# A norm spread over the last output products of a feed-forward block

## The diff under test

The first tile is turned in two lots of four parts, before products 10 and 14. Its eight splits, which stood together before product 10, stand one before each of products 11 to 17, and one behind them. The mean is separated from the normalisations: those of tiles 1 to 3 stand one before each of products 15, 16 and 17, and that of tile 4 behind the products. All splits of tiles 1 to 4 come after the products, with the mean of the last group after four of them and its normalisations after six. ScalarE squares tiles 4 to 7 between the scales of tile 0, and tile 8 before the scales of tiles 1 to 4. GpSimd's order stays.

```diff
                     if after is not None:
-                        for t in range(5):
+                        for t in range(4):
                             square(t)
                         for n in range(KB):
                             scale_and_shift(n)
-                        for n in range(KB):
-                            scale_and_shift(KB + n)
                             if n % 2 == 1:
-                                square(5 + n // 2)
-                        for n in range(KB):
-                            scale_and_shift(2 * KB + n)
+                                square(4 + n // 2)
+                        square(NT - 1)
+                        for n in range(KB, 3 * KB):
+                            scale_and_shift(n)
...
-                            if last and after is not None and m == 10:
-                                turn_tokens(0)
+                            if last and after is not None and m in (10, 14):
+                                turn_tokens(0, 0 if m == 10 else 4, 4)
...
                             if last and after is not None:
                                 if m == 6:
+                                    mean(0)
                                     normalise(0)
-                                elif m == 10:
-                                    for n in range(KB):
-                                        split_parts(n)
                                 elif m == 14:
-                                    normalise(1)
-                                elif m == 16:
-                                    for n in range(3):
-                                        split_parts(KB + n)
+                                    mean(1)
+                                elif m > 14:
+                                    normalise(m - 14)
+                                if m > 10:
+                                    split_parts(m - 11)
...
+                    def normalise(t):
+                        dve.wait_ge(powed, 1 if t == 0 else (2 if t < 5 else 3))
+                        dve.wait_ge(kept[t], 16)
+                        nc.vector.tensor_scalar(self.x[:, t], self.x[:, t], rstd[:, t:t + 1], None, ALU.mult).then_inc(normed, 1)
...
                     if after is not None:
-                        for n in range(3, KB):
+                        normalise(4)
+                        split_parts(KB - 1)
+                        for n in range(4):
                             split_parts(KB + n)
-                        normalise(2)
-                        for n in range(KB):
-                            split_parts(2 * KB + n)
+                        mean(2)
+                        for n in range(4, 6):
+                            split_parts(KB + n)
+                        for t in range(5, NT):
+                            normalise(t)
+                        for n in range(KB + 6, 3 * KB):
+                            split_parts(n)
```

More of the change, by code:

```diff
@@ L1103, in body, with turn_tokens @@
                             mm.then_inc(y_sum, 1)
-                    def turn_tokens(i):
+                    def turn_tokens(i, first_k, n_k):
                         t0, cnt = groups[i]
                         pe.wait_ge(normed, t0 + cnt)
-                        for k in range(KB):
+                        for k in range(first_k, first_k + n_k):
                             n = i * KB + k
@@ L1118, in _ @@
                     if after is not None:
-                        turn_tokens(1)
-                        turn_tokens(2)
+                        turn_tokens(1, 0, KB)
+                        turn_tokens(2, 0, KB)
                 @block.vector
@@ L1154, in body, with mean @@
                                                     ALU.mult).then_inc(y_read, 1)
-                    def normalise(i):
+                    def mean(i):
                         t0, cnt = groups[i]
```

## The computation

```python
def rms_norm(x, g):
    xf = x.astype(F32)
    y = xf * lax.rsqrt(jnp.mean(xf * xf, axis=-1, keepdims=True) + EPS)
    return (y * g.astype(F32)).astype(x.dtype)
...
def trunk_layer(x, cond, li, P, rope, ctx):
    ...
    h = rms_norm(x, P['norm1'][li]) * (1 + sc1) + sh1
    if li % 2 == 0:
        mo, new_ctx = even_mixer(h, li, P, rope, ctx)
    else:
        mo, new_ctx = odd_mixer(h, li, P, rope, ctx)
    x = x + g1 * mo
    h = rms_norm(x, P['norm2'][li]) * (1 + sc2) + sh2
    x = x + g2 * swiglu(h, P['w_ffn_in'][li], P['w_ffn_out'][li])
    return x, new_ctx
```

## The kernel as it stood

| what | value |
|---|---|
| median of three runs | 3788.87 us (3785.09 to 3792.27) |
| the profiled execution, its time and its span | 3784.86 us, span 3783.1 us |
| TensorE, VectorE, ScalarE, GpSimd busy | 3328.2, 2014.2, 1153.3, 1808.8 us |
| gate multiplications (L1153), x396 | 692 ns each |
| additions to `x` (L1032), x396 | 1294 ns each |
| squares (L999), x9, and their accumulator reads, median | 1056 and 187 ns |
| transposes of the last group wait for the normalised tile | 12.5 us |
| first matmul of the next projection | at 2062.07 us |

### Its profile

One profiled execution on the slowest core, in us unless ns is written; L12 is line 12 of the kernel. 1 busy time (PEld: TensorE's weight loads), 2 busy tenths in 40 slices (PEclk: granted clock), 3 DMA queues, 4 the chain that ended last, 5 costly groups with the idle time before them and its releaser, 6 DMA issues. The chain is left out here.

```text
span 3783.1 us, 51534 instructions
## 1 busy us (share of the span) xinstructions
PE 3328.2 (88%) x17312; PEld 2900.9 (77%) x17312; DVE 2014.2 (53%) x3608; ACT 1153.3 (30%) x2671; POOL 1808.8 (48%) x1686
## 2 busy tenths in 40 slices
PE   6989877477788999999996967888889899999998
PEld 3778646366678999999995746777768899999998
DVE  3789836677743333233325767888874233333233
ACT  4111124466633101111103117888873211101110
POOL 0621116365612455446533627888860354455445
PEclk8999989599999999999997978999999999999999
DMA  5168840300021111110102121000010111101111
GB/s 194 56 241 288 287 151 24 102 16 15 7 95 56 45 34 50 44 39 33 55 11 95 59 83 28 17 17 17 11 74 21 67 40 49 45 33 50 44 39 50
DMA packets 141403, 254.04 MB, mean 67 GB/s; under 512 B 65784, under 2 KB 81432, under 8 KB 137664
## 3 DMA queue, kind: packets, MB, share of 16 engines
q1 hardware_dynamic: 141200, 252.39, 19.6%
q10 hardware_dynamic: 80, 0.08, 0.0%
HBM read 208.30 MB, written 44.91 MB: 67 GB/s over the span
## 5 line engine op out<-in xcount | busy, mean ns | idle before, releaser
L1032 POOL TENSOR_TENSOR x<-x,ff_gated 128x512 f32<-128x512 f32 x396 | 512.1, 1294 | 341.0 <-DVE ff_gated L1153 318.4
L1026 POOL TENSOR_TENSOR ff_lo<-ff_raw,ff_hi 128x1024 fp32r<-128x1024 f32 x132 | 328.9, 2499 | 521.0 <-ACT ff_hi L966 521.0
L1153 DVE TENSOR_TENSOR ff_gated<-ff_y_banks,gate_tokens 128x512 f32<-128x512 f32 x396 | 273.6, 692 | 410.6 <-PE ff_y_banks L1102 410.6
L966 ACT ACTIVATE ff_hi<-ff_raw 128x1024 fp32r<-128x1024 f32 x132 | 137.9, 1060 | 1116.9 <-PE ff_y_banks L1102 720.5
L1131 DVE TENSOR_TENSOR ff_silu<-ff_silu,ff_up_banks 128x384 f32<-128x384 f32 x132 | 72.6, 550 | 719.4 <-PE ff_up_banks L1071 719.4
L1067 PE MATMUL ff_gate_banks<-tokens_hi,ff_hi 128*128 128x384 f32 x1056 | 355.0, 336 | 15.0 <-POOL ff_lo L1026 15.0
L1068 PE MATMUL ff_gate_banks<-tokens_lo,ff_hi 128*128 128x384 f32 x1056 | 354.6, 336 | 0.0
L1068 PE MATMUL ff_up_banks<-tokens_lo,ff_hi 128*128 128x384 f32 x1056 | 353.2, 334 | 0.0
L1067 PE MATMUL ff_up_banks<-tokens_hi,ff_hi 128*128 128x384 f32 x1056 | 352.9, 334 | 0.0
L780 PE MATMUL tile_sum<-w_hi,tokens_hi 128*128 128x512 f32 x720 | 288.8, 401 | 49.9 <-DVE w_lo L811 19.0
L1100 PE MATMUL ff_y_banks<-ff_hi,ff_hidden_hi 128*128 128x512 f32 x792 | 312.7, 395 | 14.1 <-DVE ff_hidden_lo L1135 9.1
(11 more groups left out here) (289 smaller groups left out, 7639.6 us busy)
## 6 DMA issues: line engine op xcount, KB each, us to landing
ff_raw<-in_w_ffn SPq DMA_DIRECT2D x132, 512.0 KB, 3.2
mod_unit<-in_w_mod SPq DMA_DIRECT2D x80, 512.0 KB, 5.6
scratch_mixer_in<-tile_out SPq DMA_DIRECT2D x90, 256.0 KB, 2.3
w_raw<-in_w_in_even SPq DMA_DIRECT2D x14, 1024.0 KB, 9.0
scratch_mod_acc<-qk_work SPq DMA_DIRECT2D x20, 512.0 KB, 6.5
mod_acc_back<-scratch_mod_acc SPq DMA_DIRECT2D x20, 512.0 KB, 4.7
x<-in_x SPq DMA_DIRECT2D x18, 512.0 KB, 8.3
q_double<-scratch_mixer_in SPq DMA_DIRECT2D x72, 128.0 KB, 2.4
```

What stands on the lines that cost most here:

```text
L1026: pool.tensor_tensor(lo[:, u], raw[:, slot], hi[:, u].bitcast(F32), ALU.subtract).then_inc(lo_done, 1)
L1032: pool.tensor_tensor(self.x[:, t, cols], self.x[:, t, cols], y[:, m % YB], ALU.add).then_inc(added, 1)
```

## On the chip

Change in run time: -0.23%.

The program takes 3777.23 us after the change and 3786.61 us before it (medians of 12 runs each), 9.4 us less. The ratio after to before is 0.9977, with a 95% interval from 0.997 to 0.9985: the gain is clear of noise, but whether it is more than 0.2% is not. The profiled execution after the change has a span of 3775.2 us, against 3783.1.

What follows compares the result with a forecast made beforehand. VectorE, holding up the last group's products, was taken as the bound: 2006.8 + 4 x 2.4 + 3 x 3.1 = 2025.7, ending at 2049 (8 us earlier; 15 without collisions). Expecting 11 us gave 3778 us, range 3771 to 3785.

Steps and rivals of the forecast that it cites:

- VectorE's queue sets the end of this stretch: Last group's output products: VectorE holds them up, and the next projection begins only after its last split at 2057.48 us.
- The block of eight splits: Before product 10 of the last group: eight splits delay its multiplication to 2012.66 us, after product 9's at 2004.31.
- The collisions with GpSimd: Products 11 to 17: beside GpSimd additions, 2.4 us per product with a small split, 3.1 with a normalisation as well.
- the mean between two cases: End of VectorE's last split: 11 us earlier expected, between 8 with collisions and 15 without.
- The sum with collisions: Product 10 to the last split: product 17 at 2025.7, first wide split at 2029, end at 2049, 8 us earlier.
- the sum without them: Same stretch without GpSimd collisions: products keep nearly 1.36 us, VectorE ends near 2043, 15 us earlier.
- 2006.8 for product 10: Last group: the starting time in us to which four products at 2.4 and three at 3.1 are added.
- the likeliest case: Whole program: faster by over 0.2%, chance 0.72.
- The other side: Last group's products: TensorE idles and clocks lower, 4.5 us per product, last split 2 us later, program 3791 us.

## Afterwards

### Why the prediction was right, and where its middle was not

The forecast was 3778 us, some 11 us faster; the program takes 3777.23 us, 9.4 us less than before. A product is here one of the 18 output products of the last group, and a split VectorE's copy and subtraction that divide a part of the normalised tokens into a high and a low part.

**VectorE's queue sets the end of this stretch: right, and the main cause of the gain.** The prediction had VectorE hold up the products, and the next projection start when its last split is done; from the end of that split to the projection's first matmul it is 4.59 us before and after. VectorE works in program order, and before the change it stood idle for 19.32 of the 52.48 us from product 9's multiplication to the last split; after it, for 3.74 of 42.84. The 15.58 us of waits that vanish, less 5.94 us by which VectorE is busier, are the 9.64 us by which the next projection's first matmul comes sooner, and nothing of it is lost later (1721.03 us from there to the end of the span before, 1720.75 after).

**The gain is a sum of four steps.** They were made in one order, with one profiled execution of each kernel. From the old kernel's 57.76 us between product 9 and the next projection, moving the three wide splits behind the products takes 2.29 us, giving each of three products one normalisation in place of four before one of them takes 2.64, taking the mean of the last tiles between splits that fill the wait for it, with ScalarE's squares drawn ahead, takes 3.53 (3.36 when the order of VectorE alone is undone in the new kernel), and spreading the first tile's eight splits takes 1.18. About 1.2 us of the 2.64 belong to a TensorE clock that rose earlier in one of these executions, so the normalisations are worth 1.4 to 2.6 us and the spread splits 1.2 to 2.4. The execution of the kernel before had the late clock too: it took 5.49 us from product 10 to product 13, against 4.14 with the early one, so that with an early clock the whole gain would be about 8.3 us, by an estimate from these rows. By the program's time alone the step of the normalisations cannot be told from none (3782.84 us without it, 3783.52 with it); the timeline alone shows it.

**The block of eight splits was not the main cost.** It was the most visible wait, and was named first in the prediction: product 10 came 8.35 us behind product 9. With that block put back into the new kernel, and ScalarE's squares in an order that fits it, the program takes 3778.46 us and the stretch 49.30 us, only 1.18 more. Most of what spreading saves in front of product 10 it gives back after it, 17.52 us from product 10 to product 17 against 11.91.

**The collisions with GpSimd: right in kind, and priced nearly right.** From one normalisation that took 1.77 us beside an addition, a product with a small split was put at 2.4 us and one with a normalisation too at 3.1; measured are 2.2 (2010.36 - 2008.16), and 3.16, 2.82 and 2.79. Four subtractions took about 1.4 us in place of 0.29, three copies 1.3 in place of 0.22, one normalisation 1.78 in place of 0.75: 8.7 us in all, 1.7 before the change. (The difference is more than the 5.94 us of extra busy time, as neighbouring operations overlap a little in the trace and their overlap is counted once.) With seven additions cut to one column, which leaves the sum into `x` incomplete, VectorE's work and order being the same, the stretch falls to 41.68 us and the program to 3769.6: 6.44 us, or two fifths of a possible 16.1 (9.64 + 6.44), are lost to these collisions.

The Trainium skill, page "SBUF — State Buffer", section "Who interferes with whom", says that a VectorE operation with two inputs in SBUF contends with a GpSimd operation that reads SBUF, that one in a two-port mode, which copies and scalar operations can enter, contends with GpSimd too, and that of the two whoever issues first holds the shared ports for its whole length while the other is blocked. The traces agree: the subtraction that began 0.03 us behind an addition of 1.29 us took 1.42; the normalisation that began 0.23 us ahead of one kept its 0.74 us, and the addition took 1.66; the multiplications, with one input in PSUM, kept 0.69 us also inside an addition (in the kernel before, the one at 2018.15 while GpSimd added from 2017.62 to 2020.27). No row shows which mode the copies and normalisations ran in.

**The step that was off: the mean between two cases.** The sum with collisions came to 8 us (8.3 unrounded), the sum without them to 15, and the forecast took 11 as if a part of them might be missed. No row stood behind that, and every product paid. So the sum with collisions was the right one, but too dear: from product 10 to product 17 it had 18.9 us (4 x 2.4 + 3 x 3.1) where 17.52 were measured. The rest of it fits. Its 2006.8 for product 10, for which it names no row, is 2.49 us behind product 9 and agrees with the end of that multiplication, measured 2.52 behind; from product 17's end to the first wide split it had 3.3 us and the trace 3.67, and from there to the last split 20.2 and 19.83. The stretch gained 9.64 us, about as far above the sum as below the 11, and that the total fell within 1 us of the forecast is partly luck: the forecast started from 3788.87 us, the median of three runs, and the median of twelve is 2.3 us lower, which made up for a gain put too high. Likewise the likeliest case, faster by over 0.2%, came out by little: 0.23%, with an interval from 0.15 to 0.3.

**The other side, a TensorE at its lower clock between slow products: did not come.** Each product met one slow operation of VectorE and not two, and took 2.2 to 3.2 us in place of the 4.5 feared. TensorE did stand idle between products 10 and 17, for 1.51 us at the longest, but its granted clock is 1.00, the upper level of 2.4 GHz, all the way from product 9 to product 17 after the change; before it, with idle times of 3.28 and 3.85 us over the same products, the mean was 0.83.

### What to carry to other kernels

An engine that works in program order is best judged by its idle time up to the end of the stage, not by its longest wait: here the block that looked worst was worth 1.2 to 2.4 us, while 3.4 us lay in two waits near the end that could be filled with work that was ready. Before small VectorE operations are put between products, see what GpSimd does at that moment: here a copy or subtraction of 0.2 to 0.3 us that started behind a GpSimd addition took 1.3 to 1.4 us, as long as the whole addition. When several parts of a change act on one stage, undo them one at a time and compare a stretch between two fixed events, as steps of 1 to 3 us are lost in the scatter of the program's time. Compare TensorE's clock in the stretch too, which here moved one step by 1.2 us.

### What was not expected of the hardware

The clock of TensorE did not come back at the same moment after the same wait. With the block of eight splits before product 10, TensorE stood idle for 3.3 us, and soon after it started again its granted clock fell to 0.50, the lower level of 1.2 GHz. In two executions with the same order of work up to product 13, one with only the wide splits moved and one with the normalisations spread as well, the granted clock from 8.2 to 9.5 us behind product 9 was 0.50 in the one and 1.00 in the other, with TensorE busy all the time in both, and product 11 came 2.56 us behind product 10 in the one and 1.40 in the other. The kernel before had the late return as well (2.56), the new kernel with the block put back the early one (1.39). The difference is about as large as some of the steps that were to be measured, and why the clock returned early in one execution and late in another stays open.
